# Three attention stages of a two-block transformer kernel with their turns put in another order

**Profiler page.** One profiled execution on the slowest core, in us unless ns is written; L12 is line 12 of the kernel. 1 busy time (PEld: TensorE's weight loads), 2 busy tenths in 40 slices (PEclk: granted clock), 3 DMA queues, 4 the chain that ended last, 5 costly groups with the idle time before them and its releaser, 6 DMA issues.

```text
span 2215.3 us, 29675 instructions
## 1 busy us (share of the span) xinstructions
PE 1809.5 (82%) x11364; PEld 1486.9 (67%) x11364; DVE 1348.1 (61%) x2191; ACT 772.5 (35%) x1244; POOL 891.9 (40%) x855
## 2 busy tenths in 40 slices
PE   7999968999999988699997897796556658677676
PEld 7999968999999987689997786763222223233232
DVE  5766764875676466656645664675666668444343
ACT  5444333543444345444433454322122222211111
POOL 5511530552530451461000120356555556666663
PEclk9999988999999999799998898897778889787788
DMA  7775733665655563355543444588878889999995
GB/s 234 222 269 181 228 103 135 192 214 185 207 187 175 203 196 115 128 164 179 189 171 105 130 142 134 190 306 346 342 286 326 331 325 382 367 388 363 367 378 223
DMA packets 247976, 515.47 MB, mean 233 GB/s; under 512 B 16017, under 2 KB 157634, under 8 KB 247874
## 3 DMA queue, kind: packets, MB, share of 16 engines
q0 software_dynamic: 83024, 301.01, 36.8%
q1 hardware_dynamic: 164178, 211.92, 28.9%
q10 hardware_dynamic: 672, 1.18, 0.2%
HBM read 508.81 MB, written 5.26 MB: 232 GB/s over the span
## 4 chain that ended last, share of the span: by engine, by line
PE 54%; DVE 23%; issue 12%; ACT 5%; another core or an unknown queue 4%; DMA 2%; POOL 1%; DVEq 0%; ACTq 0%; SPq 0%
PE P L1081 10%; PE PX L633 8%; PE PX L635 8%; PE PX L634 8%; PE P L633 6%; PE P L635 5%; PE P L634 5%; DVE WL L1572 3%; ACT WH L1138 3%; DVE early_u L2151 3%; DVE late_u L2151 2%; DVE WL L1578 1%; DVE M L1786 1%; DVE hTl L1617 1%
## 5 line engine op out<-in xcount | busy, mean ns | idle before, releaser
L1572 DVE TENSOR_TENSOR WL<-WR,WH 128x2048 fp32r<-128x2048 f32 x134 | 322.8, 2409 | 285.4 <-ACT WH L1138 285.3
L633 PE MATMUL PX<-hTh,WH 128*128 128x256 f32 x1616 | 465.7, 288 | 34.5 <-DVE WL L1572 21.0
L634 PE MATMUL PX<-hTl,WH 128*128 128x256 f32 x1616 | 460.9, 285 | 0.0
L635 PE MATMUL PX<-hTh,WL 128*128 128x256 f32 x1616 | 460.6, 285 | 0.0
L1138 ACT ACTIVATE WH<-WR 128x2048 fp32r<-128x2048 f32 x134 | 255.9, 1910 | 357.7 <-PE P L635 217.2
L1081 PE MATMUL P<-late_v,M 128*128 128x512 f32 x480 | 236.5, 652 | 148.8 <-ACT M L1507 74.8
L1081 PE MATMUL P<-early_v,M 128*128 128x512 f32 x544 | 268.4, 653 | 94.3 <-issue 52.4
L633 PEld LDWEIGHTS PX<-hTh,WH 128*128 128x128 f32 x1616 | 313.9, 194 | 40.0 <-DVE WL L1572 19.2
L634 PEld LDWEIGHTS PX<-hTl,WH 128*128 128x128 f32 x1616 | 314.1, 194 | 0.8 <-issue 0.7
L635 PEld LDWEIGHTS PX<-hTh,WL 128*128 128x128 f32 x1616 | 313.9, 194 | 0.0
L1081 PEld LDWEIGHTS P<-late_v,M 128*128 128x128 f32 x480 | 99.5, 211 | 284.1 <-issue 205.2
(11 more groups left out here) (339 smaller groups left out, 3171.0 us busy)
## 6 DMA issues: line engine op xcount, KB each, us to landing
WR<-in_ffn_w_up SPq DMA_DIRECT2D x88, 1024.0 KB, 7.4
WR<-in_ffn_w_down SPq DMA_DIRECT2D x44, 1024.0 KB, 6.2
adaW<-in_w_ada POOLq DMA_DIRECT2D x48, 512.0 KB, 4.8
WR<-in_diff_w_in SPq DMA_DIRECT2D x14, 1024.0 KB, 7.5
WR<-in_w_in SPq DMA_DIRECT2D x13, 1024.0 KB, 6.9
WR<-in_mem_w_kv SPq DMA_DIRECT2D x8, 1024.0 KB, 7.9
WR<-in_peer_wq SPq DMA_DIRECT2D x8, 1024.0 KB, 8.4
WR<-in_pool_w_in SPq DMA_DIRECT2D x6, 1024.0 KB, 7.0
```

The source lines that it names most:

```text
L633: mm(o, wh, xh, start=first, stop=False, skip_group_check=skip)
L634: mm(o, wh, xl, start=False, stop=False, skip_group_check=skip)
L635: return mm(o, wl, xh, start=False, stop=last, skip_group_check=skip)
L1572: tt(split_view(WL, U % 2, kind), raw(c % 2, kind, h), split_view(WH, U % 2, kind).bitcast(F32), ALU.subtract)\
```

**Starting point.**

| what | value |
| --- | --- |
| median of three runs | 2225.47 us (2220.67 to 2228.96) |
| profiled execution, its own time | 2216.49 us |
| its span in the profile | 2215.3 us |
| PE, PE weight loads | 1809.5 us (82%), 1486.9 us (67%) |
| DVE, ACT, POOL | 1348.1 us (61%), 772.5 us (35%), 891.9 us (40%) |
| granted TensorE clock, mean | 0.907 of full |

**Reference program.**

```python
def memory_attention(xq, mem_k, mem_v):            # 4 heads of 128; used beside both mixers of block one
    s = jnp.einsum('bshd,bmhd->bhsm', q, mem_k).astype(jnp.float32) * (X_HEAD_DIM ** -0.5)
    p = jax.nn.softmax(s, axis=-1)
    o = jnp.einsum('bhsm,bmhd->bshd', p.astype(mem_v.dtype), mem_v)
...
def hybrid_mixer(h, w_in, w_out, rel_bias):        # block two: 8 + 8 heads of 64, taken in 8 pairs
    proj = h @ w_in
...
    y_moba = moba_attention(to_bhsd(mq, MOBA_HEADS), to_bhsd(mk, MOBA_HEADS),
                            to_bhsd(mv, MOBA_HEADS), rel_bias[:MOBA_HEADS])
...
    y_dsa = dsa_attention(to_bshd(dq, DSA_HEADS), to_bshd(dk, DSA_HEADS), to_bshd(dv, DSA_HEADS),
                          iq.reshape(B, S, IDX_HEADS, IDX_DIM), ik_n, iw * IDX_HEADS ** -0.5,
                          rel_bias[MOBA_HEADS:])
    y = jnp.concatenate([y_moba, y_dsa], axis=-1)
    return y @ w_out
```

**Change tried.** The diff alters no operation and no size; it alters the order in which each engine issues them, and with that the banks of some transposes and the numbers waited for.

- In the generic attention (memory heads and differential heads) `result` of head i - 1 comes at the end of turn i, behind the copy of the transposed probabilities (`pt`) on ACT and behind the dense work on DVE. Before, `result` of head i - 2 came ahead of the dense work, and the loop had one turn more.
- In the differential stage each turn 0 to 9 has exactly one half (4 to 13), turn 10 has the first half of the output projection, turn 11 the second with the transposes of the subnorm; half 3 moves ahead of the turns. Before, turn 7 had two halves and turn 9 none. Two columns of the order of halves are swapped.
- DVE takes a finished half out of PSUM ahead of the split of the next one, in the differential stage, the hybrid mixer and the projections of the memory.
- In the hybrid mixer PE does probabilities times values of pair i - 1 behind the first dense half of turn i, not ahead of it, and `pair_result` follows on ACT and DVE; the third half of the output projection moves from turn 8 to turn 7; one wait for four relus of the index scores is split in two.

```diff
--- before.py
+++ after.py
@@ -301,7 +301,7 @@
     phase("pool_out", lambda: add_rows(a["pool_w_out"][0], [0, 2, 4, 6]))
     ffn(0, 1)
     ffn(1, 0)
-    DIFF_ORDER = "x0 x1 q0 k0 v0 q1 k1 q2 k2 v1 q3 v2 k3 v3".split()
+    DIFF_ORDER = "x0 x1 q0 k0 v0 q1 k1 q2 k2 v1 q3 k3 v2 v3".split()
     cols_phase("diff_in", a["diff_w_in"][0], [dict(q=0, k=1024, v=2048, x=3072)[o[0]] + 256 * int(o[1]) for o in DIFF_ORDER])
     phase("diff_out", lambda: add_rows(a["diff_w_out"][0], [8, 10, 0, 2, 4, 6]))
     ffn(1, 1)
@@ -392,11 +392,10 @@
 
 
     POOL_SLOTS = {i: 2 + i for i in range(4)}
-    DIFF_SLOTS = {0: [3], 1: [4], 2: [5], 3: [6], 4: [7], 5: [8], 6: [9], 7: [10, 11], 8: [12], 10: [13]}
-    SUBNORM = {9: 0, 13: 1}
-    SUB_BANKS = [(2, 3), (4, 5)]
+    DIFF_SLOTS = {i: 4 + i for i in range(10)}
+    SUB_BANKS = [(4, 5), (6, 7)]
     IN2_SLOTS = {0: [5, 6], 1: [7, 8], 2: [9, 10], 3: [11, 12], 4: [13]}
-    OUT2_SLOTS = {5: 0, 6: 1, 8: 2}
+    OUT2_SLOTS = {5: 0, 6: 1, 7: 2}
 
     def rb(x):
         return 16 * (x % 2)
@@ -906,20 +905,20 @@
         for t in range(2):
             last = nc.tensor.transpose(P[2][:, t * 128:t * 128 + 128], rstd[:, t * 128:t * 128 + 128], ident[:])
         last.then_inc(S["rcol_tr"], 1)
+        half("diff_in", 3)
         pe.wait_ge(S["bank_free"], diff_posted["x1"])
 
         def out_half(v):
             if v == 0:
                 pe.wait_ge(S["bank_free"], phases["diff_in"]["E"] + 14)
-                pe.wait_ge(S["on_lo"], 2)
-            if v >= 4:
+                pe.wait_ge(S["mod_ready"], 10)
+            if v >= 2:
                 pe.wait_ge(S["on_lo"], v - 1)
             rows_half(phases["diff_out"]["U"] + v, 8 + 2 * v if v < 2 else 2 * v - 4, v == 0, v == 5)
 
         def subnorm(b):
             pe.wait_ge(S["on_ready"], b + 1)
-            if b == 0:
-                pe.wait_ge(S["mod_ready"], 10)
+            pe.wait_ge(*((S["logits_ready"], ATT["moba"]) if b == 0 else (S["o_ready"], ATT["moba"])))
             for r, bank in enumerate(SUB_BANKS[b]):
                 for n in range(4):
                     h, t = 4 * b + 2 * r + n // 2, n % 2
@@ -927,14 +926,14 @@
                 last.then_inc(S["oss_ready"], 1)
 
         def dense_diff(i):
-            for j in DIFF_SLOTS.get(i, []):
-                half("diff_in", j)
+            if i in DIFF_SLOTS:
+                half("diff_in", DIFF_SLOTS[i])
             if i == 10:
+                out_half(0)
+            if i == 11:
                 subnorm(0)
-            if i == 11:
-                out_half(0)
+                out_half(1)
         attention(heads_of("mem1") + heads_of("diff"), dense_diff)
-        out_half(1)
         out_half(2)
         subnorm(1)
         for v in range(3, 6):
@@ -983,7 +982,7 @@
                 if h >= 2:
                     last.then_inc(S["idx_products"], 1)
         half("in2", 4)
-        pe.wait_ge(S["idx_relu"], 4)
+        pe.wait_ge(S["idx_relu"], 2)
 
         def pair_scores(i):
             a = ATT["moba"] + i
@@ -999,7 +998,10 @@
             a = ATT["moba"] + i
             pe.wait_ge(S["prob_ready"], a + 1)
             pe.wait_ge(S["pt_ready"], a)
-            pe.wait_ge(S["o_ready"], a)
+            if i:
+                pe.wait_ge(S["o_ready"], a)
+            else:
+                pe.wait_ge(S["idx_relu"], 4)
             for c in range(2):
                 for t in range(2):
                     nc.tensor.transpose(P[6][:, c * T + t * 128:c * T + t * 128 + 128], LBP[:, a % 2, c, 128 * t:128 * t + 128], ident[:])
@@ -1025,14 +1027,17 @@
         for i in range(PAIRS + 1):
             if i + 1 < PAIRS:
                 pair_scores(i + 1)
-            if i >= 1:
-                pair_weighted(i - 1)
-            for j in IN2_SLOTS.get(i, []):
+            fill = IN2_SLOTS.get(i, [])
+            for j in fill[:1]:
                 half("in2", j)
             if i in OUT2_SLOTS:
                 if OUT2_SLOTS[i] == 0:
                     pe.wait_ge(S["bank_free"], p["E"] + 14)
                 out2_half(OUT2_SLOTS[i])
+            if i >= 1:
+                pair_weighted(i - 1)
+            for j in fill[1:]:
+                half("in2", j)
             if i < PAIRS:
                 pair_transposes(i)
         out2_half(3)
@@ -1226,7 +1231,7 @@
                 if between:
                     between(v)
 
-        def attention(units, dense):
+        def attention(units, dense, late=lambda i: None):
             def exps(x):
                 a = x["a"]
                 act.wait_ge(S["neg_max"], a + 1)
@@ -1280,16 +1285,17 @@
                 nc.scalar.activation(actH[r0:r1, x["tile"]], P[x["base"] + 3][r0:r1, 0:T], copy).then_inc(S["o_hi"], 1)
 
             exps(units[0])
-            for i in range(len(units) + 2):
+            for i in range(len(units) + 1):
                 if i < len(units):
                     normalise(units[i])
                 if i + 1 < len(units):
                     exps(units[i + 1])
-                if i >= 2:
-                    result(units[i - 2])
                 dense(i)
                 if i < len(units):
                     pt(units[i])
+                if 1 <= i <= len(units):
+                    result(units[i - 1])
+                late(i)
 
         act.dma_start(lamw, a["diff_lambda"][0].partition_broadcast(128)).then_inc(S["lam_landed"], 16)
 
@@ -1355,7 +1361,7 @@
         nc.scalar.activation(small[:, 2:4], small[:, 0:2], ACT.Exp).then_inc(S["lam_exp"], 1)
         late_norm("diff_in", X_AFTER["down10"] - 4)
         p = phases["diff_in"]
-        for j in range(3):
+        for j in range(4):
             split(p["U"] + j + 2)
             if j == 0:
                 late_std("diff_in")
@@ -1373,18 +1379,20 @@
                     .then_inc(S["on_hi"], 1)
 
         def dense_diff(i):
-            for j in DIFF_SLOTS.get(i, []):
-                split(phases["diff_in"]["U"] + j + 2)
-            if i in SUBNORM:
-                subnorm_std(SUBNORM[i])
+            if i in DIFF_SLOTS:
+                split(phases["diff_in"]["U"] + DIFF_SLOTS[i] + 2)
             if i == 10:
+                split(phases["diff_out"]["U"] + 2)
+            if i == 11:
                 subnorm_hi(0)
-            if i == 11:
-                split(phases["diff_out"]["U"] + 2)
-            if i == 12:
                 split(phases["diff_out"]["U"] + 3)
-        attention(heads_of("mem1") + heads_of("diff"), dense_diff)
+
+        def late_diff(i):
+            if i == 8:
+                subnorm_std(0)
+        attention(heads_of("mem1") + heads_of("diff"), dense_diff, late_diff)
         p = phases["diff_out"]
+        subnorm_std(1)
         split(p["U"] + 4)
         subnorm_hi(1)
         split(p["U"] + 5)
@@ -1454,14 +1462,17 @@
         for i in range(PAIRS + 1):
             if i < PAIRS:
                 pair_normalise(i)
-            if i >= 1:
-                pair_result(i - 1)
             if i + 1 < PAIRS:
                 pair_exps(i + 1)
-            for j in IN2_SLOTS.get(i, []):
+            fill = IN2_SLOTS.get(i, [])
+            for j in fill[:1]:
                 split(phases["in2"]["U"] + j + 2)
             if i in OUT2_SLOTS:
                 split(phases["out2"]["U"] + OUT2_SLOTS[i] + 2)
+            if i >= 1:
+                pair_result(i - 1)
+            for j in fill[1:]:
+                split(phases["in2"]["U"] + j + 2)
             if i < PAIRS:
                 pair_pt(i)
         split(phases["out2"]["U"] + 5)
@@ -1900,9 +1911,9 @@
         for l in range(2):
             p = phases[f"kv{l}"]
             for j in range(4):
-                split(p["U"] + j + 2)
                 dst = memK[:, l, 2 * j:2 * j + 2] if j < 2 else memV[:, l, :, (j - 2) * 256:(j - 2) * 256 + 256]
                 post_copy(p["U"] + j, p["E"] + j, dst)
+                split(p["U"] + j + 2)
                 if l:
                     window_counts(j)
 
@@ -1974,8 +1985,8 @@
 
         def half_diff(j):
             p = phases["diff_in"]
-            split(p["U"] + j + 2)
             if j == 0:
+                split(p["U"] + 2)
                 late_rstd("diff_in")
             if j == 4:
                 dve.wait_ge(S["rcol_tr"], 1)
@@ -1985,7 +1996,9 @@
                 dve.wait_ge(S["rcol_ready"], 1)
             (post_values if is_values("diff_in", j) else post_scaled)(p["U"] + j, p["E"] + j, dest_diff(j), bank0("diff_in"))
             ada("diff_in", j)
-        for j in range(3):
+            if j:
+                split(p["U"] + j + 2)
+        for j in range(4):
             half_diff(j)
 
         def subnorm_scale(b):
@@ -2004,18 +2017,18 @@
                     actH[:, h:h + 2].rearrange("p a b -> p (a b)").bitcast(F32), ALU.mult, ALU.subtract).then_inc(S["on_lo"], 1)
 
         def dense_diff(i):
-            for j in DIFF_SLOTS.get(i, []):
-                half_diff(j)
-            if i in SUBNORM:
-                subnorm_scale(SUBNORM[i])
+            if i in DIFF_SLOTS:
```

(24 more changed lines are left out.)

**Effect.** Run time went down by 1.1%.

The kernel after took 2195.26 us (median of four, 2191.62 to 2199.9) against 2225.6 us before. The ratio is 0.989 with a 95% interval from 0.987 to 0.991, so it is faster by about 24 us (19 to 30); the two medians lie 30.3 us apart. The profiled execution took 2199.9 us, the longest of its four; its span is 2198.7 us, only 16.6 us under that of before, whose profiled execution (2216.49 us) lay 9 us under its own median.

A forecast was written before the change was run, and what follows sets the result against it. A ScalarE/VectorE loop was taken to pace the differential stage's steady turns, TensorE close behind. Gains of 17 (differential), 7 (hybrid) and 2 us (pooling) sum to 26, from 2225.6 to 2200 us; range 2186 to 2215.

The forecast's parts named there:

- the turn without a half: Differential stage, 910 to 935 us: one half per turn fills TensorE's hole, 8 of 10 idle us.
- The loop: Differential stage, steady turns: moving outcome and PSUM copy could shrink 11.1 us by 2.1; counted 5 plus 4 us.
- PE allows less than the loop: Differential stage: TensorE, busy 32.42 of 40 us from 870 to 910 us, allows at most 7.6 us gain there.
- The split of the 17 us: Differential stage: 5 and 4 us from steady turns, 8 from the empty turn, 2 from clock, less 2 for second subnorm.
- the second subnorm: Differential stage: it costs 2 us, having only one output half to hide behind.
- The clock: Differential stage, 910 to 935 us: granted clock is 0.68; filling the hole gives about 2 us.
- The hybrid mixer: TensorE's 8.8 us of waits for transposed probabilities go behind a dense half; about 5 us stay gained, plus 2, sum 7.
- the bank freed earlier: Hybrid mixer: about 2 us gained where the bank is freed earlier.
- turns with a single half: Hybrid mixer: here transposes wait for the outcome just made, so about 5 of 8.8 us stay gained.
- The pooling mixer: TensorE waits 9.2 us for outcomes; an earlier outcome takes perhaps 2 us of it.
- The strongest counter-argument of the prediction: VectorE's late outcome holds back sums and logits: 1.2 us in each of 24 turns (29 us), time 2228 us.

The follow-up runs named there:

- the distribution alone: The new distribution of halves over the turns, with outcomes ahead of the dense work and differential-stage copies behind the splits as in the kernel before; ratio 0.995 against before.
- one experiment: Kernel before with the new order, its old distribution of halves, and the first subnorm's square root back in turn 9; ratio 0.993, median 2208.11 us.

**Why the prediction came true in sum, and which of its steps did not.**

The prediction was 2200 us (2186 to 2215) with a sum of 26 us: 17 in the differential stage, 7 in the hybrid mixer, 2 in the pooling mixer. Measured were 2195.26 us and about 24 us (19 to 30). That the sum fits so well is partly luck: the differential stage gave 3.4 us more than forecast and the feed-forward behind it 2.6 us that were not in the sum, and the two mixers gave 7.6 to 10 us less.

**The main cause.** The order of the pieces on ScalarE and VectorE in the differential stage gave nearly all of the gain. The stage gave 20.4 of the 22.8 us that the stages show up to the end of the hybrid mixer, 191.3 us before and 170.9 us after. PE's work in it stayed the same (busy 153.1 us from 788 to 977 us before, 152.9 us from 788 to 959 us after), so the gain is idle time of PE. What made PE idle was a closed loop of ScalarE and VectorE in each turn: ScalarE's copy of a weight half, VectorE's subtraction that gives the rest (the split), then sums, differences, logits and maxima on VectorE, exponentials on ScalarE, and the next weight copy. The change took two pieces out of it: the outcome of the head before (1.2 us) and the copy of a finished half out of PSUM (0.7 to 0.9 us). The turns that carry the outcome of a differential head went from 11.1 to 9.14 us, the three ahead of them, with outcomes of memory heads, from 10.0 to 9.5 us. With this order alone, and the halves still two in turn 7 and none in turn 9, the stage took 171.6 us: the order gives 19.7 us. It holds a third move, a square root that leaves the turn without a half; with that one undone the stage took 176.9 us, so the two pieces alone are worth about 14 us.

**The loop: right; its worth over the turns: too large.** The prediction named both pieces and said that the loop could shrink by 2.1 us; it shrank by 1.96 us where the outcome is that of a differential head, and by 0.5 us where it is that of a memory head, since VectorE's part of it (0.42 us) then stands behind the split and so in the loop. From the maxima of the first head to those of the ninth it was 66.9 us before and 61.0 after: 6 us, where the prediction counted 9. With the copy out of PSUM put back behind the split the turn was 9.7 to 10.1 us and the stage 176.0 us, which shows that the two engines set the turn. The prediction also said that PE allows less than the loop. From 836 to 880 us PE is busy 44.00 of 44 us after the change, 38.43 before; but with the copy put back these turns grew from 9.5 to 10.1 us, and from 880 to 910 us PE is busy 25.53 of 30 us, so PE sets the turn in neither stretch.

**The split of the 17 us: wrong.** The prediction gave 9 us to the shorter loop and 10 to the turn without a half, less 2 for the second subnorm. The order alone gave 19.7 us and the distribution on top of it 0.7 us, which is within the scatter. The two are not terms of a sum: with the old order the new distribution is worth 8.8 us. The step that failed was to read PE's idle time from 910 to 935 us as a lack of PE work in that turn: with the order alone, and still no half there, PE is busy 33.23 us from 910 to 950 us, where it was 24.42 before and is 32.67 after. What held PE up was VectorE and ScalarE. Between the weight copies of turns 8 and 10 it was 24.4 us before and 15.6 us with the order alone. Of these 8.8 us, 3.0 us are the two pieces again. About 3.3 us are a square root, for which VectorE waited, that ScalarE did behind the exponentials of turn 9 with a table load of 1.28 us on either side; the change moved it to the end of turn 8, which the prediction did not count. The last 2.5 us are VectorE instructions that GpSimd's work stretched less.

With the order of after, the halves of before and the square root back in turn 9 the stage took 176.9 us, 5.3 us more; with a half in turn 9 the same edit cost nothing (169.7 us), since the split of that half covers it. The 0.7 us is no clean price of the distribution either: in after the stretching adds 5.6 us between these two copies, with the order alone 1.4 us, so without it a half in turn 9 might bring up to 5 us, an estimate from these rows. The ScalarE: Activation LUTs page of the Trainium skill, section What ACT_TABLE_LOAD costs, gives about 1283 ns for the load and a further drain of about 1380 ns for a change of table set. The trace with the order alone agrees with the first (1.28 us) and shows no such second part: the load starts at 909.23 us, 0.03 us behind the end of the instruction before it, the square root follows at 910.52 us, and the load back at 910.84 us.

**The clock: 2 us forecast in this stage, its worth left open.** From 910 to 950 us the granted clock was 0.71 before and 0.87 after, each a mean over time at the two levels, 1.2 and 2.4 GHz. The feed-forward behind the stage, unchanged by the diff, was 2.6 us shorter (201.3 to 198.7 us). In the kernels with the order of after it lasted 198.7 to 199.9 us, in those with the copy or the outcome put back 201.2 and 201.5 us. Its first 25 us ran at 1.00 of full speed where it had been 0.93, but with the turns of the hybrid mixer put back, and the same differential stage as after, they ran at 0.93 too and the feed-forward took 199.9 us. So the clock does not explain all of it, and no run isolates it.

**The hybrid mixer: the mechanism right, the term mis-sized, 7 us forecast and 1.4 measured.** The wait for transposed probabilities fell from 8.8 to 0.9 us, as forecast, and a wait of the scores for a copy out of PSUM from 4.4 to 0.2 us (the bank freed earlier, forecast at 2 us). The prediction also said that in turns with a single half the transposes would wait for the outcome just made, and left about 4 us for it (8.8 less the 5 that stay gained); it was 15.8 us in 4 waits, where before it was 3.1 us in one. What the 4 us leave out is the place of the outcome: on VectorE it stands behind a split of 2.3 us, which waits for ScalarE's weight copy of 1.9 us, which waits for the end of PE's half. VectorE's splits of the weights show the gain come and go: the kernel after enters the stage 20.6 us ahead of before (1158.18 against 1178.81 us), is 32.1 us ahead in turn 4, behind the last half of the projection (1294.92 against 1327.06 us), and 23.4 us ahead in turn 6 (1324.45 against 1347.90 us). With the products and outcomes of turns 4 to 8 put back ahead of the dense half, and turns 0 to 3 as after, the stage took 174.0 us in place of 185.2 and the kernel 2189.6 us in place of 2195.3. So the move is good for the turns with two halves, where the second half covers the outcome, and gave its gain back in the turns with one.

**The pooling mixer: 2 us forecast, none found.** PE's wait for outcomes fell from 9.2 to 7.1 us, and the wait of the transposes for the normalised probabilities rose from 6.0 to 8.9 us, so idle time only changed its place (15.2 us of both before, 16.0 after). The outcome's place does this: in a kernel with the outcomes back ahead of the dense work the two waits were 9.7 and 6.0 us, and the stage took 173.1 us, as with the order alone (173.2 us). The strongest counter-argument of the prediction, an outcome that holds back what stands behind it, was thus real where its price was not: 15.8 us of waits in four turns of the hybrid mixer, about 3 us in the pooling mixer, and not 1.2 us in each of 24 turns. That 1.2 us was ScalarE's length of an outcome; on VectorE it takes 0.42 us, and for the differential heads VectorE has no part in it.

**What to carry to other kernels.**

Where several in-order engines share a turn, look for the closed loop among them before counting idle time of the busiest engine: whatever stands in that loop and isn't needed by it (an outcome, a copy that frees a bank, a square root for later) can be worth its length in every turn, and idle time of the matmul engine need not be a lack of work for it. Place a piece where the engine waits anyway, and ask what stands ahead of it on each engine that it passes, not only how long it takes itself: 0.42 us of work behind a split came with waits of up to 5.9 us. A rule that is right for turns with two dense pieces can be wrong for turns with one, so judge an order turn by turn.

**What the runs showed that was not expected.**

- Two cures for one hole: the distribution alone gave 8.8 us, the order alone 19.7 us, both 20.4 us. The square root's place was worth 5.3 us with an empty turn 9 (one profile against another) and nothing with a half in it.
- The unchanged feed-forward behind the differential stage was 1.4 to 2.6 us shorter in the kernels with both pieces out of the loop. In four of these five its first 25 us had a granted clock of 1.00 instead of 0.93, in the fifth 0.93 as before; the cause is open.
- In half of the profiles a weight chunk of the first feed-forward came late by 8.6 to 9.3 us of ScalarE's time, in code that no edit touched. With the order alone the median is 12.7 us above after, and the stages differ by 1.2 us.
- VectorE's small instructions stretch in several kernels and end with an instruction of GpSimd: a copy of two columns takes 1.75 us instead of 0.17 us from 907.20 us while GpSimd multiplies a 128 x 1024 tile (1.90 us from 907.04 us), and both end at 908.94 to 908.95 us. Between the weight copies of turns 8 and 10 this adds 5.6 us after the change, 3.9 before and none in one experiment. No run isolated the cause.
